# A transformer block in two token halves: the second half's memory attention inside the expert stage

**Profile.** One profiled execution on the slowest core, in us unless ns is written; L12 is line 12 of the kernel. 1 busy time (PEld: TensorE's weight loads), 2 busy tenths in 40 slices (PEclk: granted clock), 3 DMA queues, 4 the chain that ended last, 5 costly groups with the idle time before them and its releaser, 6 DMA issues.

```text
span 2063.0 us, 20597 instructions
## 1 busy us (share of the span) xinstructions
PE 1441.0 (70%) x7068; PEld 762.0 (37%) x7068; DVE 1271.6 (62%) x2770; ACT 575.2 (28%) x1384; POOL 878.2 (43%) x657
## 2 busy tenths in 40 slices
PE   7998868887898757677567566656666656765554
PEld 6776758775675622122112112212212212211110
DVE  2333954443223277777777777677777777777764
ACT  5336423332331122222222222222222222222222
POOL 4221522221331055555454545455555454555452
PEclk9999989898899878778788879788868878877766
DMA  5111410002411389999999999999999999999996
GB/s 204 62 62 51 153 43 1 2 2 74 161 62 41 84 354 420 421 421 421 419 420 404 421 419 408 421 405 421 416 404 415 420 414 421 405 421 405 422 410 278
DMA packets 85625, 598.53 MB, mean 290 GB/s; under 512 B 9840, under 2 KB 9840, under 8 KB 15504
## 3 DMA queue, kind: packets, MB, share of 16 engines
q0 software_dynamic: 73728, 536.90, 63.2%
q1 hardware_dynamic: 11792, 60.31, 8.4%
HBM read 588.79 MB, written 4.19 MB: 287 GB/s over the span
## 4 chain that ended last, share of the span: by engine, by line
DMA 38%; PE 10%; DVE 8%; POOL 4%; issue 3%; ACT 2%; DVEq 0%; POOLq 0%; ACTq 0%
DMA arena<-experts,arena 38%; PE ps L1518 9%; DVE arena L1705 5%; POOL arena L1460 4%; ACT arena L1593 2%; PE ps L1480 1%; ACT arena L1586 1%; DVEq L1615 0%; DVE arena L1644 0%; POOL arena L1466 0%; DVE arena L1646 0%; DVE arena L1647 0%; DVE arena L1620 0%; DVE arena L1622 0%; DVE arena L1619 0%
## 5 line engine op out<-in xcount | busy, mean ns | idle before, releaser
L1518 PE MATMUL ps<-arena 128*64 128x512 f32 x2048 | 683.1, 803 | 442.6 <-ACT arena L1593 442.2
L1460 POOL DMA_INDIRECT arena<-experts,arena x512 | 611.7, 1195 | 679.1 <-PE ps L1518 532.9
L1705 DVE CUSTOM_DVE_ANT_0 arena<-arena 128x1024 f32<-128x1024 f32 x512 | 650.5, 1282 | 295.6 <-DMA arena<-experts,arena 286.8
L1518 PEld LDWEIGHTS ps<-arena 128*64 128x64 f32 x2048 | 153.9, 168 | 863.1 <-ACT arena L1593 644.7
L1586 ACT ACTIVATE arena<-arena 128x2 f32<-128x2 f32 x256 | 52.1, 204 | 931.2 <-DVE arena L1705 931.2
L1480 PE MATMUL ps<-arena 128*128 128x256 f32 x512 | 156.9, 438 | 8.1 <-PEq L250 8.1
L1593 ACT ACTIVATE arena<-arena 128x64 f32<-128x64 f32 x512 | 150.2, 340 | 8.4
L1480 PEld LDWEIGHTS ps<-arena 128*128 128x128 f32 x512 | 98.1, 211 | 122.9 <-issue 112.3
L317 POOL TENSOR_TENSOR w_lo<-slab,w_hi_mem 128x2048 fp32r<-128x2048 f32 x11 | 50.3, 4579 | 173.6 <-ACT w_hi_mem L308 173.6
L963 POOL TENSOR_TENSOR arena<-arena 128x512 f32<-128x512 f32 x40 | 56.1, 1410 | 146.1 <-DVE arena L1033 123.9
L317 POOL TENSOR_TENSOR w_lo<-slab,w_hi_mix 128x2048 fp32r<-128x2048 f32 (+1 forms) x10 | 46.4, 4645 | 92.1 <-ACT w_hi_mix L308 92.0
(11 more groups left out here) (290 smaller groups left out, 2197.2 us busy)
## 6 DMA issues: line engine op xcount, KB each, us to landing
slab<-w_in SPq DMA_DIRECT2D x9, 1024.0 KB, 4.9
arena<-w_pq SPq DMA_DIRECT2D x16, 512.0 KB, 8.1
arena<-experts,arena POOLq DMA_INDIRECT x512, 12.5
slab<-w_mk SPq DMA_DIRECT2D x4, 1024.0 KB, 4.8
slab<-w_mv SPq DMA_DIRECT2D x4, 1024.0 KB, 4.8
slab<-w_out SPq DMA_DIRECT2D x4, 1024.0 KB, 4.8
slab<-w_mq SPq DMA_DIRECT2D x4, 1024.0 KB, 4.7
slab<-w_mo SPq DMA_DIRECT2D x4, 1024.0 KB, 4.8
```

The lines of the kernel that those rows point to most:

```text
L1460: pool.indirect_dma_start(m.ring[g % slots], None, dram["experts"], bass.IndirectOffsetOnAxis(ap=m.idx[n % 2][:, c:c + 1], axis=0)).then_i ...
L1518: last = pe.matmul(ps[W * j:W * (j + 1), ACC + 2 * (n % 2) + half, :], m.spot[b % 2][:, i, :], m.ring[(TOPK * n + GATHERS * b + i) % slots ...
L1705: last = dve.tensor_tensor_reduce(u, u, m.hrep[t][c % ROWS], 1.0, 0.0, ALU.mult, ALU.add, m.dot[n % 2][:, c:c + 1])
```

**Old kernel.**

| | before |
|---|---|
| time, median of 3 runs | 2059.27 us (2058.13 to 2061.8) |
| profiled execution: its time / its span | 2064.83 us / 2063.0 us |
| PE / DVE / ACT / POOL busy | 1441.0 / 1271.6 / 575.2 / 878.2 us |
| gathers of experts (software queue) | 536.90 MB in 73728 packets |
| all other loads and stores (hardware queue) | 60.31 MB in 11792 packets |
| first gather issued | 729.8 us |

**Task.**

```python
x = x + concat(ya, yb) @ w_out
x = x + mem_xattn(rmsnorm(x, g_mem), rmsnorm(mem, g_memkv), w_mq, w_mkv, w_mo)  # 4 heads of 256, 256 memory tokens
x = x + peer(rmsnorm(x, g_ffn), w_pq, sub_keys, expert_u, expert_v)
return rmsnorm(x, g_final)

def peer(h, w_pq, sub_keys, expert_u, expert_v):        # T = 512, D = 1024
    q = (t @ w_pq).reshape(T, 8, 2, 128)
    s = einsum('thpd,hpkd->thpk', q, sub_keys)          # 128 keys in each of 2 halves
    sv, si = top_k(s, 16)
    cand = sv[:, :, 0, :, None] + sv[:, :, 1, None, :]
    cv, ci = top_k(cand.reshape(T, 8, 256), 16)
    idx = i1 * 128 + i2                                 # one of 16384 experts
    gates = softmax(cv)
    # for each token and head, 16 experts k:
    hid = gelu(einsum('td,thkd->thk', t, expert_u[idx])) * gates
    out = einsum('thk,thkd->td', hid, expert_v[idx])
```

**Modification.** The token tiles are taken in two halves, NA = 2 tiles (TA = 256 tokens) each. The memory block does the first half alone and stores the second half's `yT` to DRAM (`y_spill`). The expert block then makes 16 visits (8 heads for the first half, 8 for the second) of 2 units each, still 32 units. A list of steps, `late_steps()`, holds the memory attention of the second half in small pieces: after the expert products of a batch TensorE does two of them, and ScalarE and VectorE do theirs one to two batches later. The late products use plain float32 matmuls on unsplit slabs, which are loaded again, as are the keys, the values, `x` and the gains; `w_pq` is read once for each half. The expert sums have one PSUM accumulator of two banks instead of two, and `add` comes after the first batch of a unit instead of the third. Around unit 16 the queries and the choice of experts follow a schedule of their own.

```diff
-            sp.dma_start(m.x1, dram["x"].rearrange("(t p) d -> p t d", p=P)).then_inc(S["x1_in"], 16)
+            sp.dma_start(m.x1, dram["x"][0:TA, :].rearrange("(t p) d -> p t d", p=P)).then_inc(S["x1_in"], 16)
             sp.dma_start(m.gm, dram["g_mem"].to_broadcast([P, D])).then_inc(S["x1_in"], 16)
             load_slabs(sp, S, slabs, S_WO + NSLAB, S_MQ + NSLAB)
+            sp.dma_start(dram["y_spill"].rearrange("p (a b) -> p a b", b=TA), m.yT[:, :, TA:T]).then_inc(S["y_out"], 16)
...
-                    for t in range(NT):
+                    for t in range(NA):
...
-UNITS = PH * NT
+VISITS = 2 * PH
+UNITS = NA * VISITS
 GATHERS = 2
 BATCHES = TOPK // GATHERS
 HALF = TOPK // 2
+TURNOVER = UNITS // 2 - AHEAD
+LATE_BANK = 5
+
+
+def late_steps():
+
+    rest = [("rest", 0)]
+    some = lambda name, first, last: [(name, i) for i in range(first, last)]
+    norm = lambda r, out: (rest + some("square", 2 * r, 2 * r + 2) + 2 * rest + some("var", r, r + 1)
+                           + some("root", r, r + 1) + 2 * rest + some(out, 0, 2) + rest)
+    steps = 8 * rest + some("wo", 0, 32) + norm(0, "xn") + some("mT", 0, 4) + 2 * rest + some("mq", 0, 32)
+    steps += some("keys", 0, 4) + rest + some("probs", 0, 1) + rest + some("turn", 0, 1) + some("probs", 1, 2)
+    steps += 2 * rest + some("vals", 0, 2) + some("turn", 1, 2) + rest + some("keys", 4, 6) + some("vals", 2, 4)
+    steps += rest + some("keys", 6, 8) + some("probs", 2, 3) + rest + some("turn", 2, 3) + some("probs", 3, 4)
+    steps += 2 * rest + some("vals", 4, 6) + some("turn", 3, 4) + 3 * rest + some("vals", 6, 8) + 2 * rest
+    steps += some("mo", 0, 32) + norm(1, "htok") + some("tT", 0, 4)
+    assert len(steps) <= 2 * BATCHES * TURNOVER
+    return steps
+
+
+def tile_of(n):
+
+    return NA * (n // (UNITS // 2)) + n % NA
+
+
+def pieces(n, b):
+
+    if n == TURNOVER:
+        return [(n + 2, 0)] if b == BATCHES - 1 else []
+    if n == TURNOVER + 1:
+        return [(n + 1, b + 1)] if b < 3 else [(n + 2, b - 4)] if b > 3 else []
+    return [(n + AHEAD, b // 2)] if b % 2 == 1 and n + AHEAD < UNITS else []
+
+
+def settles(n, b):
+
+    if b == 0 and 0 < n < UNITS - 1 and n != TURNOVER + 1:
+        return [n + 1]
+    return [n + 1] if (n, b) == (TURNOVER + 1, 3) else []
+
+
+def query_parts(n, b):
+
+    if n in (TURNOVER, TURNOVER + 1):
+        v = PH + n - TURNOVER
+        return [(v, b // 2, range(4 * (b % 2), 4 * (b % 2) + 4))] if b < 4 else []
+    v = n // 2 + 2
+    if v >= VISITS or v == PH or v == PH + 1:
+        return []
+    if n % 2 == 0:
+        return [(v, 0, range(b, b + 1))]
+    return [(v, 1, range(2 * b, 2 * b + 2))] if b < 4 else []
+
+
+def query_of(n):
+
+    if n in (TURNOVER, TURNOVER + 1):
+        return PH + n - TURNOVER
+    v = n // 2 + 2
+    return None if n % 2 == 0 or v >= VISITS or v == PH or v == PH + 1 else v
+
+
+def slab_loads(n, b):
+
+    if n in (TURNOVER, TURNOVER + 1):
+        return [(PH + 1 + n - TURNOVER, b // 2 - 1)] if b in (2, 4) else []
+    v = n // 2 + 3
+    if n % 2 == 0 or v >= VISITS or b not in (0, 4):
+        return []
+    if v == PH + 1:
+        return []
+    return [(v, b // 4)]
...
+            def late_slab(n):
+
+                if n >= 2:
+                    k = n - 2
+                    if k < 4:
+                        sp.wait_ge(S["m_wo_ps"], 2 * k + 2)
+                    elif k < 8:
+                        sp.wait_ge(S["m_mq_ps"], 2 * (k - 4) + 2)
+                    else:
+                        sp.wait_ge(S["m_mo_ps"], 2 * (k - 8) + 2)
+                src = dram[("w_out", "w_mq", "w_mo")[n // 4]]
+                sp.dma_start(late.slab[n % 2], src[:, 2048 * (n % 4):2048 * (n % 4 + 1)]).then_inc(S[f"m_slab{n % 2}"], 16)
...
+            def query_slab(v, p):
+
+                sp.wait_ge(S["q_ps"], 2 * (v - 1) + p + 1)
+                col = 2048 * (v % PH) + 1024 * p
+                sp.dma_start(m.pslab[p], dram["w_pq"][:, col:col + 1024]).then_inc(S[f"pq_in{p}"], 16)
...
+            for p in range(2):
+                query_slab(1, p)
+            sp.dma_start(both(late.yT), dram["y_spill"]).then_inc(S["m_y_in"], 16)
+            late_slab(0)
+            late_slab(1)
+            for t in range(NA):
+                sp.wait_ge(S[f"hrep{t}"], 16 * ROWS * ROWS)
+            sp.dma_start(late.x1, dram["x"][TA:T, :].rearrange("(t p) d -> p t d", p=P)).then_inc(S["m_x_in"], 16)
+            sp.dma_start(late.gain, dram["g_mem"].to_broadcast([P, D])).then_inc(S["m_gain"], 16)
+            for p in range(2):
+                query_slab(2, p)
+            sp.dma_start(both(late.km), dram["km_spill"]).then_inc(S["m_km_in"], 16)
+            sp.dma_start(both(late.vm), dram["vm_spill"]).then_inc(S["m_vm_in"], 16)
+            for n in range(UNITS):
+                if n > 0 and finishing(n - 1) is not None:
+                    store(finishing(n - 1))
+                for b in range(BATCHES):
+                    s = BATCHES * n + b
+                    for i in (2 * s, 2 * s + 1):
+                        if i < len(steps):
+                            load(*steps[i])
+                    for v, p in slab_loads(n, b):
+                        query_slab(v, p)
+            store(NT - 2)
...
-                if b == 0 and n >= 2:
-                    pe.wait_ge(S["acc_free"], n - 1)
+                if b == 0 and n >= 1:
+                    pe.wait_ge(S["acc_free"], n)
...
-                            last = pe.matmul(ps[W * j:W * (j + 1), ACC + 2 * (n % 2) + half, :],
+                            last = pe.matmul(ps[W * j:W * (j + 1), ACC + half, :],
...
+            def late_rows(i, src, first, sem, freed):
+
+                n, t, k = i // 8, i // 4 % 2, i % 4
+                half, ks = n // 2, n % 2
+                if t == 0 and k == 0:
+                    slab = first + n
+                    pe.wait_ge(S[f"m_slab{slab % 2}"], 16 * (slab // 2 + 1))
+                if n == 2 and t == 1 and k == 0:
+                    pe.wait_ge(S[freed], 1)
+                w = late.slab[(first + n) % 2].rearrange("p (k c) -> p k c", k=4)
+                last = pe.matmul(ps[:, late_bank(2 * half + t), :], src[:, 4 * ks + k, P * t:P * (t + 1)], w[:, k, :],
+                                 start=(ks == 0 and k == 0), stop=(ks == 1 and k == 3))
+                if k == 3:
+                    last.then_inc(S[sem], 1)
+
...
+                    s = BATCHES * n + b
+                    for v, p, ks in query_parts(n, b):
+                        query(v, p, ks)
+                    if b == 5 and query_of(n) is not None:
+                        key_scores(query_of(n))
                     experts(n, b)
-                if n + AHEAD < UNITS:
+                    for i in (2 * s, 2 * s + 1):
+                        if i < len(steps):
+                            step(*steps[i])
+                    if (n, b) == (TURNOVER + 1, 2):
+                        regroup(n + 1)
+                if n + AHEAD < UNITS and n != TURNOVER:
                     regroup(n + AHEAD)
 
...
+                    for i in (2 * g - 3, 2 * g - 2):
+                        if 0 <= i < len(steps):
+                            step(*steps[i])
+                    if b == 3 and query_of(n) is not None:
+                        query(query_of(n))
+                    if b == 6 and query_of(n) is not None:
+                        key_scores(query_of(n))
...
-                t = n % NT
+                x2 = m.x2[tile_of(n) // NA][:, n % NA, :]
                 dve.wait_ge(S["used"], BATCHES * (n + 1))
-                last = dve.tensor_tensor(m.x2[:, t, :], m.x2[:, t, :],
-                                         ps[:, ACC + 2 * (n % 2):ACC + 2 * (n % 2) + 2, :].rearrange("p a b -> p (a b)"),
-                                         ALU.add)
+                last = dve.tensor_tensor(x2, x2, ps[:, ACC:ACC + 2, :].rearrange("p a b -> p (a b)"), ALU.add)
                 last.then_inc(S["acc_free"], 1)
...
+                        if c % GATHERS == GATHERS - 1:
+                            last.then_inc(S["dot"], 1)
+                        i = 2 * g - 3 + c % GATHERS
+                        if 0 <= i < len(steps):
+                            step(*steps[i])
+                    if b == 0 and n > 0:
                         add(n - 1)
-                        if h == PH - 1 and t > 0:
-                            summed(t - 1)
-                    if n + AHEAD < UNITS and b % 2 == 1:
-                        choose(n + AHEAD, b // 2)
-                    if h == PH - 1 and t > 0 and b == 5:
```

More of the change, by code:

```diff
@@ L27 @@
 NT = T // P
+TA = T // 2
+NA = TA // P
 NMEM = 256
@@ L240, in __init__ @@
         c += TOPK * W
-        assert c <= COLS
+        assert c == b[16] + 3584
+        self.late = Late()
+        late = self.late
+        late.x1 = self.x2[1]
+        late.km = at(3840, KD, NMEM)
+        late.slab = [at(f2 + 2048 * i, 2048) for i in range(2)]
+        late.xn = at(b[3], NA, D)
+        late.qmT = at(b[3], KD, TA)
```

(143 more changed lines are left out.)

373 lines of the change are left out of this document (220 added, 153 removed).

**Predicted.** The prediction took TensorE and its hand-overs to bound the memory stage, gathers filling the DMA engines the expert stage. From 2059 us, minus 82 before the gathers, plus 70 for bytes and 3 for stalls: 2050 us (2024 to 2074).

**Effect.** Change in run time: -0.72%.

| | before | after |
|---|---|---|
| time, median | 2058.7 us (2056.57 to 2061.8, 4 runs) | 2044.51 us (2041.74 to 2046.02, 4 runs) |
| ratio to before, 95% interval | | 0.9928 (0.9912 to 0.9943) |
| profiled execution: its time / its span | 2064.83 / 2063.0 us | 2046.02 / 2044.2 us |
| first gather issued | 729.8 us | 645.5 us |
| last gather issued | 2033.3 us | 2016.5 us |

The kernel became 14 us faster (0.7%). The two profiles differ by 18.8 us, in three parts: the gathers begin 84.3 us earlier, they take 67.5 us longer, and what follows the last gather is 2.0 us shorter. The profiled execution of the kernel before lies 6.1 us above the median of its kernel, that of the kernel after 1.5 us above, so each of these parts is known to a few us only.

The account below looks back on a forecast made before the run.

Parts of the forecast that it names:

- 70 us more of bytes: Expert stage: 28.8 million bytes of added loads, at the rate of the full DMA engines, cost 70 us.
- 3 us for stalls: Expert stage: allowance of 3 us for the single accumulator and the turn-over between halves.
- That bytes set the price, and not engine work: Expert stage: gathers fill the DMA engines (414 GB/s); late products fit into idle TensorE time, so added bytes cost 70 us.
- The warning price: Expert stage: at the 352 GB/s of slab loads alone, the added bytes would cost 82 us, not 70.
- The 28.8 million bytes: Added to the expert stage: 12 MB weights, 8 MB query weights, 7.5 MB of x, y, keys, values, gains and replicated rows.
- query product: Memory stage, 550.2 to about 595 us: 13 us saved, sized by an earlier 256-column product of 31.4 us.
- output product: Memory stage, 643.2 to 687.9 us: becomes like the 96 matmuls at 226.7 to 252.0, 19 us saved.
- first projection: Memory stage: about 50 us with its unsplit slab, of which some 22 us are saved.
- attention: Memory stage: the 48 us between 595 and 643 us save about 16 us.
- the gap before the query product: Memory stage, 535.5 to 550.2 us: one of two turning gaps that together save 11 us.
- The slower case: Expert stage: late steps stretch 48 batches by 0.7 us each and loads cost more, about 2095 us; chance of slower 0.29.
- The sign from which the prediction read the room: Expert stage: gathers have slack, as they take 12.3 us to land and could take 6.0.

**Why the prediction was right.**

**The main cause.** The change trades time in a stage that leaves the DMA engines nearly idle for bytes in a stage that they bound. Without half the tokens in the memory block the first gather goes out at 645.5 us instead of 729.8, 84.3 us earlier; with the second half's loads beside them the gathers take 1371.0 us instead of 1303.5 from first to last, 67.5 us more. The difference, with 2.0 us at the end, is the 18.8 us between the profiles; the medians differ by 14 us (2058.7 and 2044.51, ratio 0.9928), in part because the profiled execution before was 6.1 us slower than its median. The forecast was 2050 us (2024 to 2074), 9 us below the kernel before: 82 us saved ahead of the gathers, 70 us more of bytes, 3 us for stalls.

**That bytes set the price, and not engine work**, was the step that carried the forecast, and runs on the changed kernel show it. With three quarters of the late products left out and all loads kept, the stretch from first to last gather was 1370.8 us, the same. With all engine work kept and ten weight slabs (10.5 MB) not loaded it was 21.8 us shorter; with the second reading of the query weights (8.4 MB) left out, 21.8 us shorter as well. So 18.9 MB cost 43.6 us, close to the 421 GB/s of the full DMA engines. In every profile, the two kernels and the six edits, the bytes moved from first to last gather divided by its length give 410 to 415 GB/s. The warning price, 352 GB/s from slab loads in a nearly idle stage, finds no support in these stretches; the medians, by which the 18.9 MB cost 53 us with some 8 us of uncertainty, do not exclude it by themselves.

**The total of 70 us was near 67.5 by luck in part: two of its terms were wrong in opposite directions.** The 28.8 million bytes were all counted beside the gathers. The hardware queue moved 24.1 MB more there (31.40 MB against 7.34), as 4.7 MB of the late loads (y, x, one gain, the first two weight slabs) were issued ahead of the first gather, when no gather ran yet. At 414 GB/s that takes 11 us off the price, to 58 us.

The eight late copies of normalised tokens (2.1 MB) were counted at the same rate, 5 us. With six of the eight left out the stretch fell by 9.5 us, which is 165 GB/s, so that all eight, in proportion, cost about 12.7 us, nearly 8 us more than counted. While they ran, the DMA share stayed at 1.01 but the rate was 314 GB/s. The kernel before had shown such copies alone at 236 GB/s with a DMA share of 1.02 (690 to 705 us). The two corrections give 66 us; the 2 us to the measured 67.5 are within what one profile can tell, and of the size of the 3 us allowed for stalls.

**What was saved ahead of the gathers** was forecast at 82 us (the rounded terms add up to 81) and is 84.3 us, term by term:

| | forecast | measured | how |
|---|---|---|---|
| query product | 13 | 18.1 | 44.7 to 26.6 us |
| output product | 19 | 21.4 | 44.3 to 22.9 us |
| first projection | 22 | 21.9 | 7.1 us of earlier start of its split part, and 32.5 to 17.7 us |
| attention | 16 | 16.9 | 48.3 to 31.4 us |
| the gap before the query product | half of 11 | 0.7 | 14.7 to 14.0 us |
| from the last matmul to the first gather | half of 11 | 5.3 | 42.3 to 37.0 us |

Two terms were mis-sized and nearly cancelled. The query product was sized by an earlier product of 192 matmuls with 256 columns, 31.4 us; but the lines of the kernel before for that stretch (195 to 226 us; busy, mean ns, idle before and its releaser) show other work in it:

```profile
L324 PE MATMUL ps<-memT_hi,w_hi_rwkv 128*128 128x256 f32 x63 | 21.0, 333 | 2.5 <-POOL w_lo L317 2.5
...
L698 PE MATMUL ps<-arena 128*128 128x512 f32 x8 | 4.2, 605 | 2.9 <-DVE memT_lo L977 2.9
```

Eight matmuls of another product took 4.2 us, and TensorE stood idle for 2.9 us ahead of them. In the changed kernel the query product alone took 26.6 us. That is still more than half of 44.7, as the prediction held: the weight loads were busy for 24.6 of the 26 us from 528 to 554, so with 256 columns they ran nearly without a pause, and the granted clock was 0.90 there, against 0.98 in the query product of the kernel before.

The gap before the query product was to shrink with its tiles, and did not: the change itself put a wait there. SyncE issues its transfers in order, and the store of y to DRAM stood behind slab loads that wait for the first projection to end; the store then takes 9.2 us, and ScalarE waited 6.6 us for it before it could write over y. With the store issued ahead of the slab loads the gap was 9.3 us instead of 14.0, and the way from the end of the first projection to the first gather 127.5 us instead of 131.9; the whole kernel took 2040.24 us. The prediction did not look at that order.

**The slower case was not reached.** It needed the late steps on TensorE to stretch a batch. In the stretch that holds them (690 to 1120 us) TensorE was busy 75% of the time and its granted clock rose to 0.94 from about 0.82 in the kernel before; with three quarters of the products left out it was 0.87 there, and the time was the same. That the engines had room shows in VectorE, which waited for gathers 341.2 us in all against 286.8 before. The sign from which the prediction read the room was a weak one: of the landing times 12.3 and 6.0 us in the kernel before, the 6.0 is that of the first gather, issued when nothing else was in the queues. In the changed kernel no gather landed in under 9.0 us, and one took 27.6 us where the copies ran.

What was not tried: the second accumulator and the order of choices around the middle of the stage, for which 3 us were allowed, and the late steps on ScalarE and VectorE. No run singles them out.

**What to carry to other kernels.**

Moving work beside a stream that fills the DMA engines costs its bytes, not its engine time: count every load that is made again and falls beside the stream, divide by the rate of the full engines, and set that against what the other stage gives back. Loads that can go out before the stream begins, as 4.7 MB did here, do not belong in the sum. A transfer of another shape has its own price; a stretch of the trace in which it runs alone gives a first one (236 GB/s here, where 165 came out beside the gathers). Here ten of the repeated weight slabs and the second reading of the query weights alone took back 43.6 us of the 84.3 gained. And look where a new store is issued: behind loads that wait, it makes its own reader wait.

**What the runs showed of the hardware.**

Not all transfers cost the same per byte at a DMA share of 1.01. Whole loads to 128 partitions beside gathers came to 433 GB/s for 18.9 MB. Copies within SBUF of 64 partitions came to 165 GB/s (six copies, 9.5 us), and while all eight were under way the core moved 314 GB/s instead of 421; fourteen such copies alone, before the gathers, moved 236 GB/s at a share of 1.02. Loads of 16 partitions cost about 1.1 us for 0.13 MB, by the difference of three runs (11.3 us for ten). A share of 1.01 thus says that the engines are taken, not that bytes flow at the full rate; the GB/s beside it have to be read as well.
